# Head buffers cleared unit by unit, and the final norm applied behind the transposes, in a two-block transformer kernel

**Profile.** The page is one execution under the profiler, slowest core; times in us unless marked ns, Lnnn a source line. Parts: engine busy times, 40 slices in busy tenths (PEclk is TensorE's granted clock), DMA queues, the critical chain, the costliest instruction groups (busy, mean ns, idle before and its releaser), DMA issues. The chain is left out here.

```text
span 3329.3 us, 51361 instructions
## 1 busy us (share of the span) xinstructions
PE 3215.9 (97%) x20358; PEld 2864.2 (86%) x20358; DVE 2035.6 (61%) x2677; ACT 1428.1 (43%) x2364; POOL 212.2 (6%) x171
## 2 busy tenths in 40 slices
PE   7999999999999999999899999999999999999998
PEld 5888886578888788877499999899899999999998
DVE  6777679657777433344455566656565666654665
ACT  5333335633243322234454444355454544364543
POOL 1000001000001000010000000202100001112000
PEclk9999999999999999999999999999999999999999
DMA  7666532046676324232156566554556665544664
GB/s 238 195 189 188 151 98 64 13 120 186 187 198 170 88 82 114 78 106 70 32 150 184 162 183 176 154 149 110 157 161 183 179 187 154 170 116 114 180 182 127
DMA packets 769565, 478.30 MB, mean 144 GB/s; under 512 B 37989, under 2 KB 746308, under 8 KB 769236
## 3 DMA queue, kind: packets, MB, share of 16 engines
q1 hardware_dynamic: 769024, 475.32, 50.2%
q10 hardware_dynamic: 340, 0.20, 0.0%
HBM read 474.40 MB, written 1.05 MB: 143 GB/s over the span
## 5 line engine op out<-in xcount | busy, mean ns | idle before, releaser
L525 ACT ACTIVATE weights_part<-weights 128x2048 fp32r<-128x2048 f32 (+1 forms) x412 | 737.3, 1791 | 869.4 <-PE psum L547 479.7
L533 DVE TENSOR_TENSOR weights_part<-weights,weights_part 128x2048 fp32r<-128x2048 f32 (+1 forms) x412 | 883.5, 2145 | 318.3 <-ACT weights_part L525 318.0
L547 PE MATMUL psum<-normed,weights_part 128*128 128x512 f32 (+1 forms) x4752 | 971.7, 366 | 25.3 <-DVE normed L911 11.6
L547 PEld LDWEIGHTS psum<-normed,weights_part 128*128 128x128 f32 x4752 | 817.0, 191 | 171.2 <-issue 26.2
L547 PE MATMUL psum<-unscaled,weights_part 128*128 128x256 f32 x6864 | 860.3, 286 | 12.9 <-DVE unscaled L691 8.6
L547 PEld LDWEIGHTS psum<-unscaled,weights_part 128*128 128x128 f32 x6864 | 839.9, 193 | 25.5 <-issue 10.8
L547 PE MATMUL psum<-hidden,weights_part 128*128 128x256 f32 (+1 forms) x4224 | 680.7, 323 | 0.0
L547 PEld LDWEIGHTS psum<-hidden,weights_part 128*128 128x128 f32 x4224 | 614.3, 190 | 61.3
L406 POOL TENSOR_TENSOR square<-square,rinvs 128x256 f32<-128x256 f32 (+1 forms) x39 | 49.9, 1281 | 2373.5 <-ACT rinvs L391 2372.2
L1176 DVE SCALAR_TENSOR_TENSOR stage<-weights,cond,stage 128x768 f32<-128x768 f32 x154 | 148.3, 1024 | 0.0
L923 DVE TENSOR_TENSOR rinvs<-rinvs,psum 128x256 f32<-128x256 f32 (+1 forms) x88 | 45.8, 521 | 161.6 <-ACT rinvs L809 161.6
(11 more groups left out here) (459 smaller groups left out, 2889.8 us busy)
## 6 DMA issues: line engine op xcount, KB each, us to landing
weights<-in_l_ffn_w_in SPq DMA_DIRECT2D x176, 512.0 KB, 5.1
weights<-in_ffn_w_gu SPq DMA_DIRECT2D x176, 512.0 KB, 5.0
weights<-in_l_mod_w SPq DMA_DIRECT2D x168, 384.0 KB, 3.4
weights<-in_w_in SPq DMA_DIRECT2D x34, 1024.0 KB, 5.2
weights<-in_w_gate SPq DMA_DIRECT2D x64, 512.0 KB, 5.4
weights<-in_l_ffn_w_out SPq DMA_DIRECT2D x64, 384.0 KB, 4.1
weights<-in_ffn_w_down SPq DMA_DIRECT2D x64, 384.0 KB, 4.0
weights<-in_l_ffn_w_out SPq DMA_DIRECT2D x64, 320.0 KB, 3.4
```

Of the source, the lines that this page charges most:

```text
L525: k.nc.scalar.activation(k.parts[part][0][:, W], k.slots[slot][:, W], ACT.Copy).then_inc(k.high_done, 1)
L533: k.nc.vector.tensor_tensor(k.parts[part][1][:, W], k.slots[slot][:, W], k.parts[part][0][:, W].bitcast(F32), ALU.subtract).then_inc(k.spl ...
L547: mm = k.nc.tensor.matmul(to, left[a], right[b], start=first and n == 0, stop=last and n == len(PASSES) - 1)
```

**Starting point.**

- median of 3 runs: 3333.94 us (3329.04 to 3339.54)
- profiled execution, its own time: 3331.12 us
- its span: 3329.3 us
- busy: PE, PEld, DVE, ACT, POOL: 97%, 86%, 61%, 43%, 6%
- granted TensorE clock, mean: 0.982
- granted clock in 2096 to 2104 us, and 2112 to 2120 us: 0.85, 1.00
- first clearing starts, last one ends, first mixer: 2093.68, 2099.53 us
- DMA queue issues in the first mixer: selector copies, fifth unit's weights: 2095.55 and 2095.90, 2096.22 us
- weights issued to landed, 256 KB and 1024 KB: 3.2, 5.1 us
- GpSimd L2737, beside a VectorE L533 and alone: 3.26, 1.30 us
- first L429 matmul (sums of squares) starts; last four: 3314.61; 3316.29 to 3316.87 us
- reciprocal (L464) ends; spreading matmuls (L452) end: 3317.37; 3318.64 us
- a PE transpose, mean duration: L1407, L1198: 421, 272 ns
- eight L429 matmuls at full clock: 0.95 us
- granted clock from 3318 us to the end: 0.50
- VectorE copy of a bank (L1416); the last one ends: 0.69; 3326.89 us
- first store issued; last bytes move; end of the span: 3324.36; 3328.6; 3329.3 us

**Computes.**

```python
def rms_norm_2(x, g):            # cut: x * rsqrt(mean(x*x) + 1e-6) * g
    ...

def second_block(x, ...):
    cos, sin = rope_tables(positions)
    for l in range(2):
        x = x + 0.5 * swiglu_2(rms_norm_2(x, ffn1_norm[l]), ffn1_w_gu[l], ffn1_w_down[l])
        x = x + hybrid_mixer(rms_norm_2(x, mix_norm[l]), cos, sin, l, w_in[l], ...)
        x = x + 0.5 * swiglu_2(rms_norm_2(x, ffn2_norm[l]), ffn2_w_gu[l], ffn2_w_down[l])
    return rms_norm_2(x, final_norm)

def hybrid_mixer(h, cos, sin, layer_idx, w_in, ...):
    (aq, ak, av, bq, bk, bv, bf, cq, ck, cv,
     dq, dk, dv, diq, dik, diw) = jnp.split(h @ w_in, points, axis=-1)
    # aq, ak, dq, dk, diq, dik are rotated by position (cos, sin); four kinds of attention follow
    ...
```

**Modification.** GpSimd clears one buffer ahead of each of its cosine products 1 to 6, in the order bq, bk, ik, ak, dk, ck, each after the cosine product before it; VectorE waits for a buffer's clearing only where it first writes that buffer. At the end, `FinalTokens` takes the place that the next norm's parts have elsewhere: ScalarE multiplies each chunk of x by the gain alone, TensorE transposes seven chunks right behind the last product and ahead of the sums of squares, and the eighth behind them; the inverse rms, which is now a factor per partition, is applied by VectorE (two banks) and ScalarE (two banks) as they read PSUM. The spreading matmuls, the scaling of the eight chunks on VectorE and one `Block` are gone there. The order of the stores is 0, 2, 1, 3.

```diff
@@ -447,6 +447,8 @@
         sum_parts(k, pe, tokens, sums_bank(k, last), kept).then_inc(t["added"].sem, 1)
         if following is not None:
             following.finish(pe)
+        if following is not None and following.final:
+            return
         pe.wait_ge(t["inverse"].sem, t["inverse"].base + 1)
         for b, columns in blocks:
             mm = k.nc.tensor.matmul(k.spread[:, columns], inverse[:, b:b + 1].broadcast_to([P, P]), k.const("ident"),
@@ -546,42 +548,6 @@
     for n, (a, b) in enumerate(PASSES):
         mm = k.nc.tensor.matmul(to, left[a], right[b], start=first and n == 0, stop=last and n == len(PASSES) - 1)
     return mm
-
-
-def norm_tokens(k, tokens, gain, shift=None, dst=None, parts=None):
...
 def add_product_of_parts(k, spec, tokens, source, parts, gate=None, ahead=1, bank=None):
@@ -677,7 +643,7 @@
 class Unscaled:
 
     def __init__(self, k, spec, gain, late, joined=False):
-        self.k, self.spec, self.gain, self.late, self.joined = k, spec, gain, late, joined
+        self.k, self.spec, self.gain, self.late, self.joined, self.final = k, spec, gain, late, joined, False
         sb = region(k, PARTS_4)
         self.parts = [sb(f"unscaled{n}", [P, KD, LAT], F32R) for n in range(2)]
         self.highs, self.lows = k.tally("unscaled_high"), k.tally("unscaled_low")
@@ -726,6 +692,47 @@
 
     def close(self):
         self.highs.close(KD), self.lows.close(KD)
+
+
+class FinalTokens:
+
+
+    def __init__(self, k, last):
+        self.k, self.final, self.turned_last = k, True, last
+        sb = region(k, PARTS_4 + (2 * KD + 2 * KH) * LAT * 4)
+        self.h = sb("h", [P, KD, LAT])
+        self.rows = region(k, PARTS_4)("out_rows", [P, 2, D])
+        self.highs, self.turned = k.tally("unscaled_high"), k.tally("tokens_turned")
+
+    def high(self, act, c):
+        gain = column(self.k.vec, self.k.vec_at["final"] + c)
+        self.k.nc.scalar.activation(self.h[:, c, :], self.k.x[:, c, 0:LAT], ACT.Copy, scale=gain).then_inc(self.highs.sem, 1)
+
+    def low(self, dve, c):
+        pass
+
+    def bank(self, n):
+        last = self.turned_last
+        return self.k.psum[:, (2 * (last % RING) + 1, 2 * ((last + 1) % RING) + 1, 2 * ((last + 3) % RING) + 1,
+                               2 * ((last + 1) % RING))[n]]
+
+    def turn(self, pe, some):
+        for c in some:
+            pe.wait_ge(self.highs.sem, self.highs.base + c + 1)
+            for tt in range(2):
+                mm = self.k.nc.tensor.transpose(self.bank(2 * tt + c // 4)[:, c % 4 * P:(c % 4 + 1) * P],
+                                                self.h[:, c, tt * P:(tt + 1) * P], self.k.const("ident"))
+        return mm
+
+    def begin(self, pe):
+        pe.wait_ge(self.k.banks_free, RING + self.turned_last - 2)
+        self.turn(pe, range(KD - 1))
+
+    def finish(self, pe):
+        self.turn(pe, range(KD - 1, KD)).then_inc(self.turned.sem, 1)
+
+    def close(self):
+        self.highs.close(KD), self.turned.close(1)
 
 
 def half_ffn(k, tokens, name, layer, gain, shift, gate, stream=None, ahead=0, between=None, spread=None,
@@ -819,9 +826,11 @@
                     split(split_high, act, i, at(spec, c) + depth)
                     if last:
                         act.wait_ge(k.banks_free, spec.start + c + 1 + RING)
-                        if following is not None:
+                        if following is not None and not following.final:
                             following.high(act, c)
                         square_chunk(k, act, tokens, c)
+                        if following is not None and following.final:
+                            following.high(act, c)
                     if stream is not None:
                         stream.sum(act, at(spec, c))
 
@@ -1394,34 +1403,37 @@
     return gate
 
 
-def ending(k, out):
+def ending(k, out, final):
 
     nc = k.nc
-    turned, placed, stored = (k.tally(n) for n in ("tokens_turned", "tokens_placed", "stored"))
-    rows = k.arena[:, 0:2 * D].rearrange("p (t n) -> p t n", t=2)
+    inverse, stored = k.tally("rms_inverse"), k.tally("stored")
+    placed = [k.tally(n) for n in ("tokens_placed", "vectors_placed")]
+    at = [(n // 2, slice(n % 2 * BANK, (n % 2 + 1) * BANK)) for n in range(4)]
     with nc.Block() as block:
-        @block.tensor
-        def _(pe):
-            for tt in range(2):
-                for c in range(KD):
-                    mm = nc.tensor.transpose(k.psum[:, 2 * tt + c // 4, (c % 4) * P:(c % 4 + 1) * P],
-                                             k.h[:, c, tt * P:(tt + 1) * P], k.const("ident"))
-                    if c % 4 == 3:
-                        mm.then_inc(turned.sem, 1)
-
         @block.vector
         def _(dve):
-            for n in range(4):
-                dve.wait_ge(turned.sem, turned.base + n + 1)
-                nc.vector.tensor_copy(rows[:, n // 2, (n % 2) * BANK:(n % 2 + 1) * BANK], k.psum[:, n, :])\
-                    .then_inc(placed.sem, 1)
+            dve.wait_ge(final.turned.sem, final.turned.base)
+            dve.wait_ge(inverse.sem, inverse.base)
+            for n in (0, 1):
+                tt, columns = at[n]
+                nc.vector.tensor_scalar(final.rows[:, tt, columns], final.bank(n), k.rms[:, 1, tt:tt + 1], None, ALU.mult)\
+                    .then_inc(placed[0].sem, 1)
+
+        @block.scalar
+        def _(act):
+            act.wait_ge(final.turned.sem, final.turned.base)
+            act.wait_ge(inverse.sem, inverse.base)
+            for n in (2, 3):
+                tt, columns = at[n]
+                nc.scalar.activation(final.rows[:, tt, columns], final.bank(n), ACT.Copy, scale=k.rms[:, 1, tt:tt + 1])\
+                    .then_inc(placed[1].sem, 1)
 
         @block.sync
         def _(sp):
-            for n in range(4):
-                sp.wait_ge(placed.sem, placed.base + n + 1)
-                sp.dma_start(out[0][(n // 2) * P:(n // 2 + 1) * P, (n % 2) * BANK:(n % 2 + 1) * BANK],
-                             rows[:, n // 2, (n % 2) * BANK:(n % 2 + 1) * BANK]).then_inc(stored.sem, 16)
+            for n in (0, 2, 1, 3):
+                tt, columns = at[n]
+                sp.wait_ge(placed[n // 2].sem, placed[n // 2].base + n % 2 + 1)
+                sp.dma_start(out[0][tt * P:(tt + 1) * P, columns], final.rows[:, tt, columns]).then_inc(stored.sem, 16)
             sp.wait_ge(stored.sem, 64)
 
 
@@ -2644,6 +2656,7 @@
              ("dk", 0), ("va", 0), ("va", 1), ("cq", 0), ("ck", 0), ("bv", 0), ("cv", 0), ("dv", 0))
 COLUMN_AT = dict(aq=0, ak=512, va=1024, bq=1536, bk=1792, bv=2048, cq=2308, ck=2564, cv=2820, dq=3076, dk=3332, dv=3588, iq=3844)
 FORGET_AT, INDEX_WEIGHT_AT, INDEX_KEY_AT = 2304, 4356 + HD, 4356
+ZEROED = {1: "bq", 2: "bk", 3: "ik", 4: "ak", 5: "dk", 6: "ck"}
 ROTATED = ("aq", "ak", "iq", "dq", "dk", "index")
 SCALED = ("aq", "bq", "cq", "dq")
 KEYS = LAT + P
@@ -2724,10 +2737,14 @@
 
     @block.gpsimd
     def _(pool):
-        for name in ("bq", "bk", "ak", "ik", "dk", "ck"):
-            nc.gpsimd.memset(k.head[name], 0.0).then_inc(t["zeroed"].sem, 1)
         for c in rotated:
             r = order[c]
+            if r:
+                pool.wait_ge(t["by_cos"].sem, t["by_cos"].base + r)
+            if r in ZEROED:
+                nc.gpsimd.memset(k.head[ZEROED[r]], 0.0).then_inc(t["zeroed"].sem, 1)
+                if c == index:
+                    pool.wait_ge(t["zeroed"].sem, t["zeroed"].base + list(ZEROED).index(r) + 1)
             pool.wait_ge(t["raw"].sem, t["raw"].base + r + 1)
             if r:
                 pool.wait_ge(t["by_cos"].sem, t["by_cos"].base + r)
@@ -2812,6 +2829,11 @@
         nc.vector.tensor_scalar(diff, diff, 1.0 - lambda_init(l), None, ALU.mult)
         nc.vector.memset(ones_row, 1.0)
 
+        def zeroed_for(name):
+            for r, zeroed in ZEROED.items():
+                if zeroed == (name if name != "index" else "ik"):
+                    dve.wait_ge(t["zeroed"].sem, t["zeroed"].base + list(ZEROED).index(r) + 1)
+
         def rotate(c):
             name, part = PROJECTED[c]
             r = order[c]
@@ -2825,6 +2847,7 @@
             product.then_inc(t["by_sin"].sem, 1)
             dve.wait_ge(t["by_sin"].sem, t["by_sin"].base + r + 1)
             dve.wait_ge(t["by_cos"].sem, t["by_cos"].base + r + 1)
+            zeroed_for(name)
             if c == index:
                 for hh in (1, 0):
                     last = nc.vector.tensor_tensor(k.head["ik"][side(hh), hh, :], by_cos(c)[K, T], by_sin(c)[K, T], ALU.add)
@@ -2857,7 +2880,7 @@
                 for tt in range(2):
                     last = nc.vector.tensor_scalar(k.values[name][:, tt, part * 256:(part + 1) * 256], in_pairs(bank(c))[:, tt, :],
                                                    k.rms[:, 1, tt:tt + 1], None, ALU.mult)
-            elif name == "cq":
+            elif zeroed_for(name) or name == "cq":
```

(16 more changed lines are left out.)

**After the run.** About level: a run takes 0.48% less time than it did.

The changed kernel takes 3318.15 us (median of 5 runs, 3313.42 to 3323.70) where the one before takes 3335.10 us in the same comparison (3329.04 to 3339.54). The ratio is 0.9952, 95% interval 0.9935 to 0.9969: about 16 us faster, 10 to 22 by the interval. The profiled execution took 3313.42 us, its span is 3311.7 us, and the mean granted clock is 0.986 where it was 0.982.

What follows compares the result with a forecast made beforehand. TensorE, busy for 97% of the span, was taken to bound the kernel. The terms, 11.0 - 0.5 + 5.8 = 16.3 us, were lowered to 15.5 us for slack, giving 3318.5 us; range 3311 to 3326 us.

Steps and rivals of the forecast that it cites:

- Idle and low clock go together, 4.9 and 6.1 us.: Second block's mixer starts: TensorE's 3.35 us wait and the slow matmuls behind it vanish, 4.9 plus 6.1, 11.0 us in all.
- Take off 0.5 us for the late weights of the fifth unit.: Mixer starts: DMA queue waits for bk's clearing, weights issued about 2105 land 3.2 us later, just about reaching their split; 0.5 us lost.
- The end gives 5.8 us.: Kernel end: scaling, transposes, spreading and one block's start leave the path; end at about 3323.5 instead of 3329.3, 5.8 us.
- The clearings between the cosine products collide with the splits, 3353 us.: Mixer rotations: 2 us in each of 9 rotations of both layers reach TensorE, 36 us lost against 17 gained; slower, chance 0.02.
- The size of the slack taken off: Whole kernel: the summed gain of 16.3 us lowered to 15.5 us, as some slack will be less than counted.

**Why the prediction was right, and where a term was off.**

The forecast was 3318.5 us, 15.5 us less than before; measured were 3318.15 us and, by the ratio 0.9952, 16 us less.

**The main cause.** At the start of both mixers of the second block, VectorE waited for six buffer clearings on GpSimd of which its next work needed none. Through it TensorE idled 3.35 us ahead of its first turn (the matmul that turns VectorE's scaled outcome for the rotation), and the granted clock then fell to 0.5, 1.2 GHz, so that the matmuls behind the gap lost another 1.6 us in the first mixer and 2.8 in the second. The change takes 11 of the 16 us there: with that part alone the kernel was 11 us faster (ratio 0.9967, 0.9953 to 0.9981). The new end gives the rest, 4 to 5.5 us. It is the wait that mattered. With the clearings left in one row at the start and only VectorE's wait moved to each buffer's first writing, the ratio was 0.9965, and the stretch from a mixer's first product to its sixth unit took 24.45 us, less than the 25.27 and 25.03 of the change (29.54 and 30.73 before).

**"Idle and low clock go together, 4.9 and 6.1 us."** The forecast had the wait and the slow matmuls behind it vanish together. Right, and shown by separate runs. With 26 unread matmuls put where TensorE idled, the late turn stayed and the clock did not fall: the 48 matmuls behind it took 6.30 us, not 7.81 and 8.46. So the 5.1 and 6.3 us between the kernel before and the 24.45 us of an undisturbed stretch are about 3.5 us of late turn and, in the first mixer and the second, 1.6 and 2.8 us of clock. The second mixer's larger loss was a matter of that execution: in the run with the new end alone, whose mixers are as before, the 48 matmuls took 7.81 us in both. The Trainium skill (TensorE: Matmul & The Clock Gate, "What's actually happening") says that the array's clock is gated between 1.2 and 2.4 GHz by how busy TensorE has been of late; the levels of 0.5 and 1.00 around the gap, and the filled gap with 1.00 throughout, agree.

**"Take off 0.5 us for the late weights of the fifth unit."** This term was too small, by 0.9 us: it cost 0.82 us in the first mixer and 0.58 in the second, 1.4 together. The term stood for this: the DMA queue now waits for bk's clearing, so the fifth unit's weights start late. The issue time was close (2105.64 us against about 2105, in an execution whose mixer began 1.1 us later). The landing was not: the forecast took 3.2 us, the time of one transfer of 256 KB, but these weights are three transfers, the one of 256 KB is issued last, at 2106.70 us, and took 3.6 us, so ScalarE began its copy 4.64 us after the first issue. And the forecast looked only at whether the weights reach their own split, VectorE's computing of the unit's remainder, in time; they did, and TensorE did not wait there. The loss comes one unit later and by another way. ScalarE's copy of the fifth unit began 1.76 us later than with these weights loaded early (15.30 against 13.54 us after the mixer's first product), and VectorE has only 0.97 us of idle time there before it scales the fourth unit's outcome. It scaled that outcome 0.9 us late, and the GpSimd cosine product that follows fell onto VectorE's split of the sixth unit, which took 3.12 us instead of 2.29; TensorE waited for that split. With the landing as forecast the copy would have been about 0.8 us late, within the 0.97 us: an estimate from these numbers, which no run here tests. With the fifth unit's weights loaded ahead of the wait for the clearings, and nothing else changed, the split took 2.29 us again, TensorE's wait was 0.66 us instead of 1.48, and the stretch took 24.45 us. This is read from the traces; the kernel's time, whose interval is wider than 1.4 us, does not show it.

**"The end gives 5.8 us."** Right in kind, a little large: 5.53 us between the two profiles, 5.1 when the old end is taken from three other profiles (13.5 us from the last addition to the end of the span, against 8.4 in two others with the new end), and 4 us by the ratio of the run with the new end alone (0.9988, 0.9978 to 0.9997). The inner steps held: the transposes ahead of the sums of squares took 1.69 us (1.7 forecast) and put the reciprocal back by 0.7 us (0.9 forecast), and the first store came 3.9 us after the last addition (4.1). What was mis-sized is the stores' tail: from the first store's issue to the end of the span it took 4.6 us, where the forecast had 4.1. That end was set by the 1 MB of stores, as forecast: nothing but the DMA queue works in the last 3 us, at 350 GB/s and a DMA share of 0.93.

**"The clearings between the cosine products collide with the splits, 3353 us."** This did not happen. With the fifth unit's weights loaded early, the clearing of ak, 1.81 us, lay wholly beside a split that took its normal 2.29 us. What does collide is a cosine product, which reads SBUF, with a split, which reads two operands from it. The Trainium skill (SBUF — State Buffer, "Who interferes with whom") says just this: a VectorE instruction with two SBUF inputs contends with a GpSimd instruction that reads SBUF and not with one that only writes it, under an exclusive lock by which the order of issue decides who is blocked. The traces agree, to 0.14 us of a full wait for the first to end: a split that starts 0.97 us ahead of the product's end is 0.83 us longer, and one that starts 0.73 us ahead is 0.59 us longer.

**The size of the slack taken off.** The terms summed to 16.3 us and the forecast took 15.5, "as some slack will be less than I count", a reserve that is worked out from nothing. The stretches of the two profiles give 15.5 us, by misses that cancel: the mixers gave 11.4 us before the late weights (11.0 forecast), the late weights took 1.4 (0.5 forecast), the end gave 5.5 (5.8 forecast). That the sum meets the forecast so closely is luck. With the typical old end it is 15.1 us, and with the usual loss of clock in the second mixer, 1.6 us instead of 2.8, it is 13.9. All of these lie within the 10 to 22 us of the measured gain.

**What stays open.** The last 2 us between the two spans are in stretches that the change does not touch, and scatter among the runs. Why the same gap once cost 1.2 us more is not known either. Whether the end would gain more with the transposes behind the sums of squares was not tried.

**What to carry to other kernels.**

A wait for "all of it is ready" ahead of a loop is worth reading instruction by instruction: here one such wait cost 5.1 to 6.3 us each time, 1.6 to 2.8 us of it through the clock that fell behind the gap, and moving the wait to the first use was all that was needed. Spreading the preparation itself gave nothing here and moved a condition that the DMA queue also waited for, so a transfer started 8.3 us later in the mixer: look for everyone who waits on a semaphore before its order is changed. Next to the end of a kernel, a factor that is one number per token can go behind the transposes and be applied as PSUM is read, so that spreading, scaling, transposing and copying, one behind the other, become one drain.

**What the runs showed of the hardware.**

- The same idle time of 3.35 us cost different amounts: the 48 matmuls behind it took 7.81 us in three cases and 8.46 in one, and the turn itself 1.12 or 1.13 in the three and 2.08 in the one. Such a loss has a spread of about 1.2 us from one gap to another.
- A GpSimd memset of 128x2048 float32 beside a VectorE operation on two SBUF operands stretched neither (1.81 and 2.29 us). A GpSimd multiplication of 128x512 beside the same operation did: the split went from 2.29 to 3.12 us when the product was first, and the product from 1.30 to 3.26 us when the split was.
- Four stores of 256 KB issued within 1.83 us moved at about 350 GB/s; the span ended 4.6 us after the first issue, where stores issued 0.85 us apart, within 2.89 us, took 4.9 us.
